# Attention scores as pairs of 64-row matmuls, with the turns regrouped by pairs

## The edit

Queries of a pair of heads stay in their 64 rows each (`qm` has no zeros and isn't cleared), and the scores of a pair are four matmuls on 64 rows each, the two heads alternating; a pair uses banks 0 to 3 and waits for both maxima of the pair before. Turns and values use banks 4 to 7. Turns go by pairs, the three sample turns and the values come between them, and VectorE's and ScalarE's orders follow; the Newton steps run before the first maximum. The eight matmuls of the retention's sample columns go state terms first, then value terms.

```diff
-        qm, qs = middle.take(PAIRS, 2, P), middle.take(PAIRS, 32)
+        qm, qs = middle.take(PAIRS, P), middle.take(PAIRS, 32)
...
-        TURNS = [(0, 0), (0, 1), (1, 0), (1, 1), (2, 0), (2, 1), ("s", 0), (3, 0), (3, 1), ("s", 1), (4, 0), (4, 1), ("s", 2),
-                 (5, 0), (5, 1), (6, 0), (6, 1), (7, 0), (7, 1)]
+        TURNS = [(0, 0), (0, 1), (1, 0), (1, 1), (2, 0), (2, 1), (3, 0), (3, 1), ("s", 0), ("s", 1), ("s", 2),
+                 (4, 0), (4, 1), (5, 0), (5, 1), (6, 0), (6, 1), (7, 0), (7, 1)]
         TURN_TILES = 4
         SUMS = [0, 1, "s", 2, "os", 3]
-        JOBS = {(0, 0): 6, (0, 1): 7, (1, 0): 6, (1, 1): 7, 0: 7, (2, 0): 6, (2, 1): 7, ("s", 0): 6, (3, 0): 7, (3, 1): 6,
-                ("s", 1): 7, 1: 6, (4, 0): 7, (4, 1): 6, ("s", 2): 7, (5, 0): 6, (5, 1): 7, "s": 0, (6, 0): 6,
-                (6, 1): 7, (7, 0): 2, (7, 1): 3, 2: 1, "os": 4, 3: 5}
-        score_bank = lambda h: 2 * (2 - h % 3)
+        JOBS = {(0, 0): 4, (0, 1): 5, (1, 0): 6, (1, 1): 4, 0: 5, (2, 0): 6, (2, 1): 4, (3, 0): 5, (3, 1): 6, ("s", 0): 4,
+                ("s", 1): 7, 1: 5, ("s", 2): 6, (4, 0): 4, (4, 1): 7, (5, 0): 5, (5, 1): 6, "s": 4, (6, 0): 7,
+                (6, 1): 5, (7, 0): 6, (7, 1): 4, 2: 7, "os": 5, 3: 4}
+        score_bank = lambda h: 2 * (h % 2)
...
+            def take_both(h):
+                take_turned(h, 0)
+                take_turned(h, 1)
             exponential(0)
             exponential(1)
-            take_turned(0, 0)
+            take_both(0)
+            take_both(1)
             exponential(2)
-            take_turned(0, 1)
-            for h in range(1, 5):
-                take_turned(h, 0)
-                exponential(h + 2)
-                take_turned(h, 1)
-                if h == 1:
-                    take_sum(0)
-                else:
-                    take_turned("s", h - 2)
-                if h == 3:
-                    take_sum(1)
-            take_turned(5, 0)
+            exponential(3)
+            take_sum(0)
+            take_both(2)
+            take_both(3)
+            take_turned("s", 0)
+            exponential(4)
+            take_turned("s", 1)
+            take_sum(1)
+            exponential(5)
+            take_turned("s", 2)
+            take_both(4)
+            take_both(5)
+            exponential(6)
             exponential(7)
-            take_turned(5, 1)
             take_sum("s")
-            for h in (6, 7):
-                for n in range(2):
-                    take_turned(h, n)
+            take_both(6)
+            take_both(7)
...
-            dve.wait_ge(cleared, 4)
+            dve.tensor_tensor(qm, q_cos[:, :, 0:OWN], q_raw[:, :, 0:OWN], ALU.add).then_inc(q_done, 1)
+            dve.wait_ge(cleared, 3)
             for r in range(2):
                 rows = slice(64 * r, 64 * r + 64)
-                dve.tensor_tensor(qm[rows, :, r, :], q_cos[rows, :, 0:OWN], q_raw[rows, :, 0:OWN], ALU.add).then_inc(q_done, 1)
...
-                dve.wait_ge(scored, 2 * h + 2)
+                dve.wait_ge(scored, 4 * (h // 2) + 4)
...
+            dve.wait_ge(var_root, 1)
+            steps.done(newton(inv, var, dev2))
             scores(0)
             scores(1)
             probabilities(0)
+            probabilities(1)
+            scores(2)
+            scores(3)
+            probabilities(2)
...
-            scores(2)
-            probabilities(1)
-            scores(3)
-            probabilities(2)
+            probabilities(3)
             dve.wait_ge(ss_exp, 1)
             steps.then(dve.reciprocal(stat[:, 35:36], stat[:, 34:35]))
             dve.tensor_scalar(prob_s, prob_s, stat[:, 35:36], None, ALU.mult).then_inc(ss_prob, 1)
             scores(4)
-            probabilities(3)
-            dve.wait_ge(var_root, 1)
-            steps.done(newton(inv, var, dev2))
             scores(5)
-            probabilities(4)
             steps.wait()
             steps.then(dve.tensor_tensor(dev, dev, inv, ALU.mult))
+            probabilities(4)
+            dve.tensor_tensor(mix[:, PAIRS:, :], dev, gate, ALU.mult).then_inc(ret_mix, 1)
+            probabilities(5)
             scores(6)
-            probabilities(5)
-            dve.tensor_tensor(mix[:, PAIRS:, :], dev, gate, ALU.mult).then_inc(ret_mix, 1)
...
+            pe.wait_ge(s_summed, len(SAMPLE_UNITS))
             for h in range(RH):
                 a, r = divmod(h, 2)
-                out = ps[:, 4 + h, OWN:ROWS]
-                pe.wait_ge(s_summed, len(SAMPLE_UNITS))
-                pe.matmul(out, vr_s[:, h * RV:(h + 1) * RV], sT_s[0:DS, a, r, :], start=True, stop=False)
-                pe.matmul(out, s1[:, a, :], qrm[:, a, r, OWN:], start=False, stop=True).then_inc(ret_made, 1)
+                pe.matmul(ps[:, 4 + h, OWN:ROWS], s1[:, a, :], qrm[:, a, r, OWN:], start=True, stop=False)
+            for h in range(RH):
+                a, r = divmod(h, 2)
+                pe.matmul(ps[:, 4 + h, OWN:ROWS], vr_s[:, h * RV:(h + 1) * RV], sT_s[0:DS, a, r, :], start=False,
+                          stop=True).then_inc(ret_made, 1)
...
-            def score(h, n):
-                c, r = divmod(h, 2)
-                b, w = score_bank(h), SCORES // 2
-                if h == 0:
-                    pe.wait_ge(var_done, 1)
-                elif h < 3:
+            def score_pair(c):
+                w = SCORES // 2
+                pe.wait_ge(*((topped, 2 * c) if c else (var_done, 1)))
+                if c == 0:
                     pe.wait_ge(ss_top, 1)
-                else:
-                    pe.wait_ge(topped, h - 2)
-                pe.matmul(ps[:, b + n, 0:w], qm[:, c, r, :], kT[:, c, n * w:(n + 1) * w], start=True, stop=True).then_inc(scored, 1)
+                for n in range(2):
+                    for r in range(2):
+                        rows, b = slice(64 * r, 64 * r + 64), score_bank(2 * c + r)
+                        pe.matmul(ps[:, b + n, 0:w], qm[rows, c, :], kT[rows, c, n * w:(n + 1) * w], start=True,
+                                  stop=True).then_inc(scored, 1)
             def bank_free(job):
-                if job == (0, 1):
+                if job == ("s", 1):
...
-                    for h in range(2):
-                        score(h, 0)
-                        score(h, 1)
+                    score_pair(0)
...
-            score(2, 0)
-            score(2, 1)
-            for h in range(5):
-                for n in range(2):
-                    turn(h, n)
-                    score(h + 3, n)
-                if h == 1:
-                    value(0)
-                if h >= 2:
-                    turn("s", h - 2)
-                if h == 3:
-                    value(1)
-            turn(5, 0)
-            turn(5, 1)
+            score_pair(1)
+            def turns(h):
+                turn(h, 0)
+                turn(h, 1)
+            turns(0)
+            turns(1)
+            value(0)
+            turns(2)
+            score_pair(2)
+            turns(3)
+            turn("s", 0)
+            turn("s", 1)
+            value(1)
+            turn("s", 2)
+            score_pair(3)
+            turns(4)
+            turns(5)
             value_sample()
-            for h in (6, 7):
-                for n in range(2):
-                    turn(h, n)
+            turns(6)
+            turns(7)
```

More of the change, by code:

```diff
@@ L597, in _ @@
             pool.dma_start(cache_v.rearrange("p t n -> p (t n)"), io["cache_v"]).then_inc(cv_in, 16)
-            pool.memset(qm.rearrange("p c h n -> p (c h n)"), 0.0).then_inc(cleared, 1)
             pool.memset(qs.rearrange("p c n -> p (c n)"), 0.0).then_inc(cleared, 1)
@@ L1114, in _ @@
             steps.then(dve.tensor_tensor(qr_raw, ps[:, 0, 0:2 * ROWS].rearrange("p (a n) -> p a n", a=2), qrtab[:, 1], ALU.mult))
-            dve.wait_ge(cleared, 5)
+            dve.wait_ge(cleared, 4)
             for r in range(2):
@@ L1563, in _ @@
                 if c == 1:
-                    pe.wait_ge(q_done, 4)
+                    pe.wait_ge(q_done, 3)
                 if c == 2:
```

## What the kernel has to compute

```python
s = jnp.einsum('brcqhd,brckhd->brchqk', qb, kw).astype(F32) * (HEAD_DIM ** -0.5)
...
p, lse = _masked_softmax(s, valid[None, None, :, None])
o = jnp.einsum('brchqk,brckhd->brcqhd', p, vw.astype(F32))
...
w = jax.nn.softmax(jnp.stack(lses, axis=0), axis=0)
return jnp.sum(w[..., None] * jnp.stack(outs, axis=0), axis=0)
...
def _ret_out(o, g, gain):
    mu = jnp.mean(o, axis=-1, keepdims=True)
    var = jnp.mean(jnp.square(o - mu), axis=-1, keepdims=True)
    on = ((o - mu) * lax.rsqrt(var + EPS)).reshape(B, T, RET_V_WIDTH) * gain
    return jax.nn.silu(g.astype(F32)) * on
...
mix = jnp.concatenate([att, _ret_out(ret, gr, ret_gain)], axis=-1).astype(x.dtype)
x = x + g_a * jnp.dot(mix, w_out)
x = x + g_f * _mlp(_rms(x) * (1 + sc_f) + sh_f, w_ff1, w_ff2)
```

## The kernel as it stood

| | us |
|---|---|
| median of 3 runs | 412.46 |
| the profiled execution: its time, its span | 411.48, 409.7 |
| cores of the profiled execution, spans | 402.0 to 409.7 |
| TensorE / VectorE / ScalarE busy in the span | 393.6 / 247.0 / 126.7 |

### One profiled run, no edit

How to read it: one execution, slowest core, us unless ns; L and a number is a source line. 1 busy time by engine, 2 the same in 40 slices (tenths; PEclk the granted TensorE clock), 3 DMA queues, 4 the chain that set the end, 5 groups by cost and what they waited for, 6 DMA issues and landing times.

```text
span 409.7 us, 8012 instructions; the slowest of 8 cores (402.0 to 409.7 us)
## 1 busy us (share of the span) xinstructions
PE 393.6 (96%) x3346; PEld 351.8 (86%) x3346; DVE 247.0 (60%) x586; ACT 126.7 (31%) x298; POOL 15.9 (4%) x34
## 2 busy tenths in 40 slices
PE   7889999999999999999999999999999999999991
PEld 6567777878989899999999567899999999999991
DVE  0556742989999827711266378247799945706814
ACT  2456561144141411141230166522433331000002
POOL 1000010000000001204000010100000000000000
PEclk9999999999999999999999699999999999999998
DMA  6899999599087069816996264987499999999701
GB/s 144 241 318 318 345 316 341 190 307 306 4 269 246 2 200 326 275 72 198 273 337 239 77 246 170 322 283 314 146 318 314 338 330 339 342 331 334 300 0 55
DMA packets 11972, 100.65 MB, mean 246 GB/s; under 512 B 1616, under 2 KB 1760, under 8 KB 6560
## 3 DMA queue, kind: packets, MB, share of 16 engines
q1 hardware_dynamic: 9936, 89.16, 65.4%
q0 software_dynamic: 2000, 10.99, 8.2%
HBM read 98.76 MB, written 1.38 MB: 244 GB/s over the span
## 4 chain that ended last, share of the span: by engine, by line
PE 85%; DMA 11%; DVE 2%; ACT 1%; issue 1%; SPq 0%; DVEq 0%
PE ps L1450 27%; PE ps L1770 15%; PE ps L1808 9%; PE ps L1475 6%; DMA late<-in_w_ff 6%; PE ps L1525 5%; PE ps L1763 4%; DMA ring<-in_w_scale 3%; DMA ring<-in_w_ka 2%; PE ps L1382 2%; PE ps L1597 2%; PE ps L1430 2%; PE ps L1673 2%; PE ps L1684 1%; PE ps L1658 1%; PE ps L1626 1%
## 5 line engine op out<-in xcount | busy, mean ns | idle before, releaser
L1450 PE MATMUL ps<-w_parts,z_hi 128*128 128x256 f32 (+3 forms) x588 | 108.3, 285 | 0.0
L1450 PEld LDWEIGHTS ps<-w_parts,z_hi 128*128 128x128 f32 (+1 forms) x588 | 89.6, 185 | 5.9 <-issue 2.9
L1450 PE MATMUL ps<-w_parts,z_lo 128*128 128x256 f32 (+3 forms) x294 | 83.2, 283 | 0.0
L1450 PEld LDWEIGHTS ps<-w_parts,z_lo 128*128 128x128 f32 (+1 forms) x294 | 54.5, 186 | 0.3
L1770 PE MATMUL ps<-mid,ring 128*128 128x138 f32 x384 | 46.9, 280 | 0.0
L1770 PEld LDWEIGHTS ps<-mid,ring 128*128 128x128 f32 x384 | 46.0, 189 | 0.0
L1808 PE MATMUL ps<-mid,ring 128*128 128x136 f32 x384 | 45.0, 279 | 0.0
L1808 PEld LDWEIGHTS ps<-mid,ring 128*128 128x128 f32 x384 | 44.7, 190 | 0.0
L1295 DVE CUSTOM_DVE_ANT_0 tmp<-vr_room,xr 128x1024 f32<-128x1024 f32 x16 | 19.5, 1220 | 13.2 <-DMA vr_room<-in_w_mod 13.1
L1475 PE MATMUL ps<-w_parts,z_hi 128*128 128x512 f32 x84 | 23.4, 409 | 2.7 <-DVE z_hi L954 1.4
L688 ACT ACTIVATE xr<-ps,stat 128x256 f32<-128x256 f32 (+3 forms) x26 | 13.3, 521 | 40.6 <-PE ps L1450 40.6
(11 more groups left out here) (246 smaller groups left out, 572.2 us busy)
## 6 DMA issues: line engine op xcount, KB each, us to landing
ring<-in_w_ff SPq DMA_DIRECT2D x12, 2048.0 KB, 18.2
ring<-in_w_mod SPq DMA_DIRECT2D x9, 2048.0 KB, 11.4
late<-in_w_ff SPq DMA_DIRECT2D x4, 2048.0 KB, 21.1
ring<-in_w_kv SPq DMA_DIRECT2D x5, 1024.0 KB, 9.5
xr<-in_xT SPq DMA_DIRECT2D x8, 516.0 KB, 11.7
ring<-in_w_scale SPq DMA_DIRECT2D x8, 512.0 KB, 10.9
ring<-in_w_out SPq DMA_DIRECT2D x2, 2048.0 KB, 14.5
mid<-in_w_mod SPq DMA_DIRECT2D x2, 2048.0 KB, 15.6
```

What stands on the lines that cost most here:

```text
L1450: mm = pe.matmul(out, z[:, k, cols], w, start=(k == 0 and n == 0), stop=(k == K - 1 and n == 2))
```

## Forecast, written ahead of the run

TensorE was taken to set the attention's pace, with VectorE not far behind; 4.4 us less score work minus 1.8 us of new waits gave 2.6 us net, predicted 409.8 us, 8 in 10 between 407.0 and 412.6.

## Timing with the edit

New time over old: 0.9883, so faster.

Over 15 runs of each, taken in turn, the changed kernel takes 406.80 us (median) and the kernel before 411.69 us; the ratio is 0.9883, 95% interval 0.9859 to 0.9907. It is faster by 1.2%, 4.9 us. The ratio, and the averages over executions further down, leave out the slow ones, in which the cores of a die hold a lower clock (two of these 15 of the changed kernel, one of the kernel before). The prediction said 409.8 us and a range from 407.0 to 412.6 us. The profiled execution took 406.68 us, its slowest core 404.9 us (core 1, as before the change, with 409.7 us).

The account below looks back on a forecast made before the run.

Parts of the forecast that it names:

- The overlap: Attention scores: paired 64-row matmuls overlap on TensorE, so scores fall from 9.6 to 5.2 us, 4.4 us less TensorE time.
- The new waits: Attention: pairs 1 to 3 wait for both maxima of the pair before, about 1.8 us of new TensorE waits.
- The sample columns: Retention, ahead of the attention: grouping these matmuls has no wait behind it; no gain was counted.
- a danger for the new order: Attention: short TensorE gaps lower the granted clock as from 222 us (0.69), ending slower at 414.8 us; slower 0.11.
- The gain should reach the end: After the attention: loads of output projection and MLP are released by this work, so the net 2.6 us should last.
- the early root: Before the first maximum: three root steps, 0.72 us each, delay the first maxima about 1 us; VectorE is freer later.

## Afterwards

### Why the prediction was right on the attention and too small on the whole

The kernel became faster by 4.9 us (ratio 0.9883); 2.6 us had been forecast, and 406.8 us lies just under the range.

**Main cause.** The larger part of the gain is what the forecast counted on: the scores of two heads, on 64 rows each, overlap on TensorE. Put back on 128 rows with all else of the change kept, the attention takes 31.84 us instead of 28.31, and the kernel 409.48 us instead of 406.80. The other part, which the forecast left out, are the sample columns (eight small matmuls of the retention, just ahead of the attention): with their new order, grouped by kind, TensorE's clock stays up. This order put alone into the kernel before brings 2.1 us (ratio 0.995, interval 0.992 to 0.9979), with the attention unchanged at 31.62 us. The two don't add up: the changed kernel with the old order of the columns took 407.1 us, in four executions not measurably more.

**The overlap: right.** By the ratio of 64-row pairs to full matmuls elsewhere in the kernel, 4.4 us less TensorE work was forecast. In the chain, the scores of the 128-row version are 2.63 + 2.59 + 2.40 + 2.40 = 10.02 us; in the changed kernel a pair takes 1.40 to 1.47 us, four about 5.7. That is 4.3 us. The Trainium skill, TensorEngine Tiling (Array Packing), Key Properties, says that different tiles can work in parallel; the trace agrees, with a factor of 2.40 / 1.40 = 1.7.

**The new waits: oversized.** TensorE was to give 1.8 us of it back by waiting for both maxima of a pair. On core 1 its idle time in the attention rose from 31.62 - 30.84 = 0.78 us to 28.31 - 26.96 = 1.35, 0.57 us more. Its busy time fell by 30.84 - 26.96 = 3.88 us, somewhat less than the scores alone gave. So the attention became 3.31 us shorter instead of 2.6. VectorE is busy for 21.47 of 28.31 us there and isn't the limit.

**The sample columns: the step that failed.** The prediction put them at nothing, as they "have no wait behind them". That was true of waits, and waits were the wrong question: from the first sample column to the first state matmul TensorE was busy all the time, for 10.39 of 10.39 us before and 6.56 of 6.56 after (core 1). What changed is the time of its work, by 3.83 us, and with the attention's 3.31 us the output projection began at 257.75 us instead of the forecast 262.1. The kernel before alternates 8-row and 128-row matmuls of 8 columns (core 1, timeline):

```profile
222.64 0.38 PE L1621 MATMUL ps<-ring,vr_s 8*128 8x8 f32 x2
...
222.95 0.39 PE L1622 MATMUL ps<-ring 128*128 128x8 f32 x2
```

After the change (core 1, timeline) each kind comes once:

```profile
222.81 0.96 PE L1621 MATMUL ps<-ring 128*128 128x8 f32 x8
...
223.69 1.05 PE L1624 MATMUL ps<-ring,vr_s 8*128 8x8 f32 x8
```

On cores at full clock the way to the first state matmul falls from 7.22 to 6.56 us, 0.66 us. The Trainium skill, TensorEngine Tiling (Array Packing), Key Properties, says that a change of tiling mode drains TensorE. The trace fits this without showing it: there are six changes fewer between the two kinds, and if the whole 0.66 us is theirs, each costs about 0.11 us, an estimate. On the slowest core the larger part is the clock. Five of eight cores fell from full clock to half (0.50 of 2.4 GHz) during or just after the alternating columns, and took 8.85 or 10.4 us for what takes 6.56 now, on all eight. On core 1 before the change (from:to in us, length, busy time of PE, PEld, DVE, ACT and POOL, then the granted clock, DMA share and GB/s):

```profile
222.50:225.00 2.50, 2.50 (x17) 2.23 (x16) 0.00 (x0) 0.82 (x3) 0.00 (x0) 0.95 0.76 237
225.00:227.50 2.50, 2.50 (x11) 0.81 (x12) 0.00 (x0) 0.27 (x1) 0.00 (x0) 0.50 0.07 27
227.50:230.00 2.50, 2.50 (x8) 1.16 (x12) 0.94 (x3) 0.00 (x0) 0.00 (x0) 0.50 0.00 0
230.00:232.50 2.50, 2.50 (x27) 1.17 (x20) 0.64 (x2) 0.00 (x0) 0.00 (x0) 0.69 0.00 0
232.50:235.00 2.50, 2.50 (x36) 1.97 (x34) 2.30 (x4) 1.31 (x2) 0.00 (x0) 1.00 0.70 216
```

The prediction had the number, a granted clock of 0.69 from 222 to 233 us, and read it only as a danger for the new order, one that short gaps would bring; yet TensorE had no gaps in that stretch, and it was a price already being paid just ahead of the attention, and the change removed it. How large it was is in part luck: the five cores of this execution lost 1.6 or 3.2 us each, 1.4 us averaged over all eight, where an average execution is estimated at some 0.7 (a core's span, averaged over all cores and executions, was 405.8 us in the kernel before and 404.4 with the grouping alone; 0.66 of that is the order itself). The Trainium skill, TensorE: Matmul & The Clock Gate, Part 1, says that the clock follows how busy TensorE has been. This trace agrees in the two levels, but by the profile TensorE of core 1 was busy for 11.00 of 11.00 us (222 to 233 us) while its clock fell, so the busy share doesn't warn of it. What in the alternating order brings the clock down isn't shown: the alternation and what it starts with were not tried apart. Why some cores keep their clock under the same order (9 of 16 in two profiled executions) stays open too.

**"The gain should reach the end": only in part.** The slowest core came to the second MLP product 7 us earlier (333.18 us instead of 340.15). But around it the 16 DMA engines are busy all the time (332 to 340 GB/s from 318 to 373 us), and the core then waited 2.4 us for weights in the second product where it had waited 0.7; its last stretch grew from 69.55 to 71.72 us. With seven eighths of the last two late modulation loads left out (3.7 MB less per core; what they feed then uses older contents) these waits were gone on all cores and the kernel took 404.25 us, 2.6 us less. The two parts fail to add up at the same place, as far as one profiled execution each shows: with the sample columns put back to the old order, all cores of the changed kernel took 0.66 us more ahead of the attention and two of them 1.6 us on top, but the second product to the end then took at most 69.4 us instead of 71.7.

**The order of turns and the early root: no gain.** With 128-row scores the attention takes 31.84 us in the new order and 31.62 in the old.

### What to carry to other kernels

Read the clock column by stretch and by core before a change is costed: a stretch in which TensorE is fully busy at 0.6 of its clock is a cost that an innocent reordering nearby can remove or bring back. Try small matmuls of one shape together: here that was worth 0.66 us on every core, and more where the clock had fallen. When a kernel is near the limit of its transfers later on, look at what waits there before counting a gain made earlier as a gain at the end.

### What the runs showed of the hardware that was not expected

- TensorE's clock fell to half while the profile shows the engine never idle, during or just after four alternations of 8-row and 128-row matmuls with 8 columns: on 7 of 16 cores with that order, on 0 of 32 without it. It cost 1.6 or 3.2 us on a core.
- Moving 3.7 MB less per core late in the MLP brought the landing of a 2 MB load in the second MLP product from 20.0 to 11.6 us (median of four, core 1).
